# Expert down weights loaded in runs of 8 KB, with a new order of hidden units in transposes and folds

**Trace summary.** The page is one execution under the profiler, slowest core; times in us unless marked ns, Lnnn a source line. Parts: engine busy times, 40 slices in busy tenths (PEclk is TensorE's granted clock), DMA queues, the critical chain, the costliest instruction groups (busy, mean ns, idle before and its releaser), DMA issues.

```text
span 1543.1 us, 17797 instructions
## 1 busy us (share of the span) xinstructions
PE 1410.9 (91%) x6797; PEld 1138.7 (74%) x6797; DVE 1180.4 (76%) x1026; ACT 986.4 (64%) x971; POOL 44.7 (3%) x53
## 2 busy tenths in 40 slices
PE   5997999999798869999999999999999999999984
PEld 5956788887795658777877777877777877777773
DVE  5475455555647668888888998898898998898886
ACT  5465443334435446787777777777777787778773
POOL 1040000000002010000000000000000000000000
PEclk9999999999899979999999999999999999999998
DMA  8604445554450625999999999999999999999991
GB/s 277 217 8 151 158 170 193 188 189 164 149 188 5 232 89 202 377 381 377 371 368 368 355 380 380 371 361 384 354 364 381 380 359 373 362 364 383 381 370 47
DMA packets 184040, 430.98 MB, mean 279 GB/s; under 512 B 6780, under 2 KB 9892, under 8 KB 183956
## 3 DMA queue, kind: packets, MB, share of 16 engines
q1 hardware_dynamic: 182996, 426.82, 76.0%
q0 software_dynamic: 960, 3.05, 0.7%
HBM read 428.53 MB, written 1.05 MB: 278 GB/s over the span
## 4 chain that ended last, share of the span: by engine, by line
PE 60%; DVE 24%; issue 8%; ACT 7%; DMA 1%; SPq 0%; DVEq 0%; ACTq 0%
PE bank L1535 17%; PE bank L1537 16%; PE bank L1536 16%; DVE w_lo L954 15%; ACT w_hi L575 5%; PE bank L1848 2%; PE bank L1849 2%; PE bank L1629 1%; PE bank L1894 1%; PE bank L1594 1%; PE bank L1828 1%; DVE arena L1423 1%; DVE at_hi L1416 1%; PE bank L1819 1%; DVE arena L1398 1%
## 5 line engine op out<-in xcount | busy, mean ns | idle before, releaser
L954 DVE TENSOR_TENSOR w_lo<-raw,w_hi 128x2048 fp32r<-128x2048 f32 (+1 forms) x401 | 902.7, 2276 | 204.9 <-ACT w_hi L575 169.7
L575 ACT ACTIVATE w_hi<-raw 128x2048 fp32r<-128x2048 f32 (+1 forms) x366 | 693.1, 1907 | 202.1 <-PE bank L1537 156.0
L1535 PE MATMUL bank<-w_hi,act_hi 128*128 128x512 f32 (+1 forms) x800 | 311.3, 389 | 4.9 <-DVE act_lo L1375 3.4
L1537 PE MATMUL bank<-w_hi,act_lo 128*128 128x512 f32 (+1 forms) x800 | 308.1, 385 | 0.0
L1536 PE MATMUL bank<-w_lo,act_hi 128*128 128x512 f32 (+1 forms) x800 | 308.0, 385 | 0.0
L1848 PE MATMUL bank<-w_hi,act_hi 128*128 128x512 f32 x448 | 182.5, 407 | 22.6 <-DVE w_lo L954 21.5
L1535 PEld LDWEIGHTS bank<-w_hi,act_hi 128*128 128x128 f32 x800 | 151.7, 190 | 35.9 <-DVE act_lo L1375 3.5
L1849 PE MATMUL bank<-w_lo,act_hi 128*128 128x512 f32 x448 | 175.5, 392 | 0.0
L1537 PEld LDWEIGHTS bank<-w_hi,act_lo 128*128 128x128 f32 x800 | 151.5, 189 | 30.5
L1536 PEld LDWEIGHTS bank<-w_lo,act_hi 128*128 128x128 f32 x800 | 151.8, 190 | 29.1
L1535 PE MATMUL bank<-w_hi,at_hi 128*128 128x512 f32 x336 | 134.1, 399 | 9.0 <-DVE w_lo L954 7.6
(11 more groups left out here) (216 smaller groups left out, 1420.7 us busy)
## 6 DMA issues: line engine op xcount, KB each, us to landing
raw<-in_moe_w_gate_dram SPq DMA_DIRECT2D x111, 1024.0 KB, 6.7
raw<-in_moe_w_up_dram SPq DMA_DIRECT2D x110, 1024.0 KB, 7.5
raw<-in_moe_w_down_dram SPq DMA_DIRECT2D x110, 1024.0 KB, 5.9
raw<-in_ffn_w_gate_dram SPq DMA_DIRECT2D x14, 1024.0 KB, 5.1
raw<-in_ffn_w_up_dram SPq DMA_DIRECT2D x14, 1024.0 KB, 5.2
raw<-in_ffn_w_down_dram SPq DMA_DIRECT2D x14, 1024.0 KB, 4.9
raw<-in_b_w_in_dram SPq DMA_DIRECT2D x10, 1024.0 KB, 5.1
raw<-in_a_w_out_dram SPq DMA_DIRECT2D x4, 1024.0 KB, 5.9
```

The source lines that it names most:

```text
L575: nc.scalar.activation(w_hi[:, ring, :, 0:width], src[:, :, 0:width], ACT.Copy).then_inc(cut_hi, 1)
L954: nc.vector.tensor_tensor(w_lo[:, ring, :, 0:width], raw_at(c, turns)[0][:, :, 0:width], w_hi[:, ring, :, 0:width].bitcast(F32), ALU.subtr ...
L1535: nc.tensor.matmul(o, l_hi, r_hi, start=start, stop=False)
L1537: return nc.tensor.matmul(o, l_lo, r_hi, start=False, stop=stop)
```

**Old kernel.**

| | before |
|---|---|
| median of 3 runs | 1548.86 us (1548.65 to 1549.23) |
| profiled execution, its own time | 1545.11 us |
| its span | 1543.1 us |
| mean granted TensorE clock | 0.973 |
| PE (TensorE matmuls) busy | 1410.9 us, 91% |
| DVE (VectorE) busy | 1180.4 us, 76% |
| ACT (ScalarE) busy | 986.4 us, 64% |
| DMA packets | 184040, 430.98 MB |

**Computes.**

```python
def swiglu(h, wg, wu, wd):
    return (jax.nn.silu(h @ wg) * (h @ wu)) @ wd
...
D_MODEL = 1024
D_FF = 3584
N_EXPERTS = 8
TOP_K = 2
...
def expert_block(args):
    idx, e = args
    xb = t[idx]
    return swiglu(xb, w_gate[e], w_up[e], w_down[e])
```

**Modification.**

`load_down` gets another order for the experts' down weights: partition p of chunk j held units p, 128 + p, 256 + p and 384 + p of the chunk, and now holds units 4p to 4p + 3. A half load (two of the four rows) is thus one run of 8 KB in HBM for each partition where it was two runs of 4 KB. To bring the hidden activations into the same order, tile f of a transpose or of a folding matmul reads columns f, f + 4, f + 8, ... of its source instead of columns 128f to 128f + 127. The loads of the dense layer, the byte counts, the number of instructions and the down products stay as they are.

```diff
--- before.py
+++ after.py
@@ -366,6 +366,10 @@
         GATE, UP, DOWN = 0, 2, {"B": (4, 5), "S": (1, 3)}
         LAST_BANKS = [(0, 2), (4, 5)]
 
+        def unit(v, f):
+
+            return v.rearrange("s (p q) -> s p q", q=FT)[:, :, f]
+
         def turn_bank(k, c):
 
 
@@ -412,7 +416,9 @@
                     load(h + i, c + i, v[:, 4 * i:4 * i + 4, :], FCH, moe)
 
             def load_down(h, c, w, j, moe=False):
-                v = w.rearrange("(j q p) n -> j p q n", q=FT, p=P)[j]
+
+                order = "(j p q) n -> j p q n" if moe else "(j q p) n -> j p q n"
+                v = w.rearrange(order, q=FT, p=P)[j]
                 for i in range(2):
                     load(h + i, c + i, v[:, 2 * i:2 * i + 2, :], None, moe)
 
@@ -1884,14 +1890,14 @@
             def turn_big(r, i):
                 pe.wait_ge(prod_done, N_SEQ // 2 * r + N_BIG[i] + 1)
                 for f in range(FT):
-                    last = nc.tensor.transpose(bank[6][:, f * P:(f + 1) * P], hid_b[:, f * P:(f + 1) * P], ident[:, :])
+                    last = nc.tensor.transpose(bank[6][:, f * P:(f + 1) * P], unit(hid_b, f), ident[:, :])
                 last.then_inc(prod_turned, 1)
 
             def turn_small(src, at, done):
 
 
                 for f in range(FT):
-                    last = nc.tensor.matmul(bank[6][:, at + f * SMALL:at + (f + 1) * SMALL], src[:, f * P:(f + 1) * P],
+                    last = nc.tensor.matmul(bank[6][:, at + f * SMALL:at + (f + 1) * SMALL], unit(src, f),
                                             fold[:, :], start=True, stop=True)
                 last.then_inc(done, 1)
```

**Effect.** Run time went up by 1.1%.

| | before | after |
|---|---|---|
| median | 1548.76 us (1544.15 to 1549.23, 4 runs) | 1565.38 us (1562.20 to 1565.62, 4 runs) |
| ratio | | 1.0109, 95% interval 1.0086 to 1.0132 |
| profiled execution, its own time | 1545.11 us | 1565.45 us |
| its span | 1543.1 us | 1563.5 us |
| mean granted clock | 0.973 | 0.973 |

The account below looks back on a forecast made before the run. The ring of cut weights and the engines around it (TensorE, ScalarE, VectorE) were taken to set the pace. Loads 0 us, strided reads about 1 us: 1548.9 + 1 = 1550 us, range 1545 to 1572 us.

Parts of the forecast that it names:

- The loads are not the limit, and 8 KB runs are worth 0 us: Expert stage: no cutting wait that costs time names a load, so earlier landing of the 110 down loads books 0 us.
- The likeliest case: TensorE's transposes and folds: limited by their own rate, not column spacing; at most 1 to 2 us added, 1550 us.
- no change: Whole kernel: time stays the same, chance 0.48, against 0.15 for faster and 0.37 for slower.
- The rows that the forecast rested on: TensorE profile rows: a fold of four tiles takes 0.81 us until the next instruction, a transpose of four 0.35 us.
- slower case: TensorE's folds and transposes: strided read stretches these turns by half, 27 us more, 1576 us; chance of slower 0.37.
- TensorE has almost no idle time in the stage: Expert stage: premise of the 1576 us path, by which 27 us more on TensorE lengthen the kernel by 27 us.
- The wait of TensorE that the forecast itself named: Expert stage: TensorE waits 20.7 us for VectorE's subtraction, which waits for ScalarE's copy of the weights.

**Why the kernel became slower, and what the forecast had right.**

**The cause.** A fold is the step that turns the hidden activations of a small chunk by four matmuls with a folding matrix. Its matmuls now read their stationary operand with fp32 columns 16 bytes apart. With that, their weight loads went from 191 to 324 ns (means) and a fold of four tiles from 0.81 to 1.66 us. There are 56 folds (two for each of 28 small chunks, one of the gate and one of the up activations), 48 us of added work on TensorE, the engine that is nearest to being the limit. Over half of it (27.1 of 43.3 us in the part of the stage that was measured) fell into waits in which TensorE had stood still, and the kernel took 16.6 us more (1565.38 against 1548.76). With the strided reads and the old loads the kernel took 1566.19 us against 1548.54; with the new loads and packed reads 1547.65 us. With every packed fold issued twice, 1.70 us a fold and no strided read at all, it took 1569.89 us, also against 1548.54.

Point by point:

1. *The loads are not the limit, and 8 KB runs are worth 0 us.* Right. The engines that cut the weights into high and low parts waited for TensorE and for each other, not for data. A down load lands 5.9 us after its issue before and after, and with the new loads and packed reads the kernel gave a ratio of 1.0002 (0.9983 to 1.0021). The Trainium skill, page "DMA: Bandwidth & Descriptors", section "Specifications", puts the smallest transfer for line rate at 512 bytes. The runs here were 4 KB already, and the trace agrees in that half as many of them changed nothing.

2. *The likeliest case: the short instructions are limited by their own rate, not by the spacing of the columns, so at most 1 to 2 us are added (1550 us).* This is the step that failed: the added work was 48 us and not 1 to 2. With it fell the reason for giving "no change" the most weight. The step held for the transposes (0.35 to 0.38 us for four) and failed for the folds, which doubled. The rows that the forecast rested on showed how long a turn takes when packed. They held no strided read, so nothing in them bore on what spacing costs. The range, 1545 to 1572 us, did hold the result of 1565.38 us, but that was luck as far as the mechanism goes. The work added was much more than even the forecast's slower case had it, and the waits that took up over half of it were not in the forecast.

3. *The slower case: turns stretched by half, 27 us, all of it counted, 1576 us.* The mechanism was the right one, and both sizes were off. The folds stretched by 105% (0.85 on 0.81 us), the transposes by a tenth (0.03 on 0.35 us), and TensorE's work in the stage grew by 48 us in all. But from the first transpose to the last, where 43.3 us were added, the kernel became only 16.2 us longer. The two errors partly cancelled.

4. *TensorE has almost no idle time in the stage, so what is added counts in full.* Wrong for the size at stake. Before, TensorE stood still 0.47 us behind each gate fold until VectorE had subtracted the next weights, and 0.49 us in front of each small chunk's down products until VectorE had made their left operand. A longer fold runs in that time. Measured from the first transpose to the last, 27.1 us of the added 43.3 us were absorbed. With packed folds issued three times 89.0 us were added and 27.6 absorbed, and the kernel took 66.8 us more than the one before: a reserve that is used up, not a share that grows. With one of the two folds alone strided, that of the gate activations, only the wait behind that fold went: 12.2 us were absorbed of 21.3 added. The wait of TensorE that the forecast itself named, 20.7 us in 28 waits for VectorE's subtraction, absorbed nothing: it is 20.7 us in the changed kernel, with one fold strided and with folds issued three times.

How far apart the columns may be was measured too. With units ordered so that a turn reads every second column (8 bytes apart) the same 8 KB runs are had, a fold takes 0.85 us, and the kernel 1545.40 us against 1548.54 (ratio 0.9993, 0.9977 to 1.0009). The Trainium skill, page "Advanced Engine Details and Errata", section "SBUF Cachelines", states that SBUF is read in lines of 16 bytes, that two hits on a line are needed to hide the latency, and that a new line for each access is penalized. The folds agree with it: with two fp32 columns to a line the load takes 196 ns, with one 329, packed 192 (medians). The transposes don't follow it: their loads take 139 ns packed, 202 ns at 8 bytes and 205 at 16 (medians).

**What to carry to other kernels.**

When a new order of data in memory is paid for by a strided read on another engine, price that read by itself: here the longer runs were worth nothing, because neither engine that cuts weights waited for a load, and the strided read cost 16.6 us. If a stride is needed, choose a layout that keeps neighbours together: two columns a partition had the same long runs as four, without the cost. Added work on the busiest engine first fills the short waits behind it. Take those off the sum (here about 1.1 us for the two folds of a small chunk), and count all beyond them in full. Not every wait of the engine is such a reserve: here 9.1 us more or 61.4 us more in the stage left one of 20.7 us untouched.

**What the hardware showed that was not expected.**

- A weight load of 128 fp32 columns for a folding matmul took 192 ns packed, 196 ns with columns 8 bytes apart and 329 ns with columns 16 bytes apart (medians). A fold stands in the trace as eight matmul records, and their spacing on TensorE went from 0.10 us (0.81 / 8) to 0.21 us (1.66 / 8) at 16 bytes.
- The loads of the transposes went from 139 to 205 ns, and at 8 bytes already to 202 ns, but a transpose of four tiles at 16 bytes took 0.38 instead of 0.35 us. Why they bear the stride so much better than the folds was not tried.
